# Seven block products of the gate and up projections by another set of sums, partial sums kept in PSUM

### What is the reference?

```python
D_MODEL, SEQ, DEPTH, DEC_BATCH, DEC_SEQ = 1024, 1024, 2, 8, 8      # T = 1024 + 8*8 = 1088 tokens
D_FF, CONV_W = 2816, 3                                             # 22 tiles of 128

def _conv_ffn(h, c0, w_gate, w_up, conv_w, conv_b, w_down):
    L = h.shape[1]
    g = h @ w_gate
    u = h @ w_up
    gg = jnp.concatenate([c0.astype(g.dtype), g], axis=1)
    c = conv_b + sum(gg[:, j:j + L] * conv_w[j] for j in range(CONV_W))
    y = (jax.nn.gelu(c, approximate=False) * u).astype(h.dtype) @ w_down
    return y, gg[:, L:]

# in each of the two layers, after the mixers and the memory attention:
        h = _rms_norm(x, W['norm_ffn_g'][l])
        ...
        y, c_new = _conv_ffn(h, c0, W['ffn_w_gate'][l], W['ffn_w_up'][l], W['ffn_conv_w'][l],
                             W['ffn_conv_b'][l], W['ffn_w_down'][l])
        out['conv'].append(c_new)
        x = x + y
```

### Which lines change?

The seven products are another set (Winograd's form of Strassen's method). Products 0, 2, 4 and 6 of a pair are accumulated by TensorE in one pair of banks, without clearing it between them, and product 5 is accumulated onto product 1; product 3 has its own banks. ScalarE copies the running sums after products 0, 1 and 2. VectorE adds each copy to a PSUM result, and most of its scalings read PSUM. GpSimd makes four sums of weight blocks in a pair, not five, two of them from an earlier sum, and takes the low parts in another order. The first tap of the convolution with its bias, and the copies of its edges, go from VectorE to ScalarE. The sums of activation halves, the places of buffers and the semaphores are changed to fit; the first four hidden tiles are split for the down projection before the last pair is done.

```diff
+    def onto(pe, out, stationary, moving, k, kt, opens, chained):
+
+        (sh, sl), (mh, ml) = stationary, moving
+        pe.matmul(out, sh, mh, start=(opens and k == 0), stop=False, skip_group_check=chained)
+        pe.matmul(out, sh, ml, start=False, stop=False, skip_group_check=chained)
+        return pe.matmul(out, sl, mh, start=False, stop=(k == kt - 1), skip_group_check=chained)
...
-COMBOS = ((1, 0, 1, 1, ALU.add), (1, 0, 0, 0, ALU.subtract), (0, 0), (1, 1), (0, 0, 0, 1, ALU.add), (0, 0, 1, 1, ALU.add), (0, 1, 1, 1, ALU.subtract))
-
...
 
 def _combo_source(g, p, m):
 
-    if len(COMBOS[m]) == 2:
-        return _quarter(g.PAIR_RAW[p % 2], *COMBOS[m])
-    return g.COMBO_SUM[m]
-
-
-def _add_combo(nc, g, p, m):
-
-    raw = g.PAIR_RAW[p % 2]
-    n0, k0, n1, k1, op = COMBOS[m]
-    return nc.gpsimd.tensor_tensor(g.COMBO_SUM[m], _quarter(raw, n0, k0), _quarter(raw, n1, k1), op)
+    return _quarter(g, p, *RAW_OF[m]) if m in RAW_OF else g.COMBO_SUM[m]
+
+
+def _add_combo(nc, g, p, s):
+
+    one, two, op, m = ((_quarter(g, p, 1, 0), _quarter(g, p, 1, 1), ALU.add, 1),
+                       (g.COMBO_SUM[1], _quarter(g, p, 0, 0), ALU.subtract, 2),
+                       (_quarter(g, p, 0, 0), _quarter(g, p, 1, 0), ALU.subtract, 4),
+                       (_quarter(g, p, 0, 1), g.COMBO_SUM[2], ALU.subtract, 5))[s - 1]
...
-    k0, h0, k1, h1, op = MIXES[b]
-    return dve.tensor_tensor(_mix_sum(g, b, j), _halved(g.X[:, k0 + j, :], h0), _halved(g.X[:, k1 + j, :], h1), op)
+    X = g.X
+    one, two, op = {4: (_halved(X[:, 4 + j, :], 1), _halved(X[:, j, :], 1), ALU.subtract),
+                    2: (_halved(X[:, j, :], 0), _mix_sum(g, 4, j), ALU.add),
+                    6: (_halved(X[:, 4 + j, :], 0), _mix_sum(g, 2, j), ALU.subtract)}[b]
+    return dve.tensor_tensor(_mix_sum(g, b, j), one, two, op)
+
...
-    def bank_pair(n):
-
-        s = (n + 2) % 4
+    def banks(p, m):
+
+        s = {1: 2, 5: 2, 3: 1}[m] if m in (1, 3, 5) else 3 * (p % 2)
         return PS[:, 2 * s:2 * s + 2, 0:HALF]
+
+    def drains(p, what):
+
+        gate, up = {"y": (1, 2), "cross": (2, 1), "z": (8, 4), "x": (9, 5)}[what]
+        return p // 2 * 14 + (9 + up if p % 2 else gate)
 
     def gain(t):
...
+
+                def done(n):
+                    pool.wait_ge(whole.sem, whole.at(n))
...
+                    pool.wait_ge(pair_in[p % 2].sem, pair_in[p % 2].at(16 * (p // 2 + 1)))
+                    done(q + 2)
+                    add(p, 1)
+                    done(q + 3)
+                    pool.wait_ge(added.sem, added.at(4 * p + 1))
+                    add(p, 2)
+                    lower(p, 1)
+                    lower(p, 3)
+                    done(q + 5)
+                    add(p, 3)
+                    lower(p, 4)
+                    done(q + 6)
+                    pool.wait_ge(added.sem, added.at(4 * p + 2))
+                    add(p, 4)
+                    lower(p, 2)
+                    lower(p, 5)
+                    lower(p, 6)
                 for c in range(DOWN):
...
                 def product(n):
                     p, m = n // 7, n % 7
-                    pe.wait_ge(made.sem, made.at(n + 1))
+                    pe.wait_ge(made.sem, made.at(7 * p + (MADE if p else MADE_FIRST)[m]))
+                    if p == 0 and m >= 2:
+                        pe.wait_ge(lowered.sem, lowered.at(12 + 4 * (m - 2)))
+                    if m == 0 and p >= 2:
+                        pe.wait_ge(drained.sem, drained.at(drains(p - 2, "x")))
+                    if m == 1 and p:
+                        pe.wait_ge(drained.sem, drained.at(drains(p - 1, "z")))
+                    if m == 2:
+                        pe.wait_ge(copied.sem, copied.at(3 * p + 1))
+                    if m == 3 and p:
+                        pe.wait_ge(drained.sem, drained.at(drains(p - 1, "y")))
                     if n == 3:
                         pe.wait_ge(rooted.sem, rooted.at(1))
-                    if p == 0 and m >= 2:
-                        pe.wait_ge(lowered.sem, lowered.at((15, 16, 20, 24, 28)[m - 2]))
-                    if n >= 4:
-                        q, k = (n - 4) // 7, (n - 4) % 7
-                        if k < 3:
-                            pe.wait_ge(copied.sem, copied.at(3 * q + k + 1))
-                        else:
-                            pe.wait_ge(drained.sem, drained.at(4 * q + k - 2))
-                    out = bank_pair(n)
+                    if m == 4:
+                        pe.wait_ge(copied.sem, copied.at(3 * p + 3))
+                    if m == 5:
+                        pe.wait_ge(copied.sem, copied.at(3 * p + 2))
+                    if m == 6:
+                        pe.wait_ge(drained.sem, drained.at(drains(p, "cross")))
+                    out = banks(p, m)
                     (wh, wl), (xh, xl) = g.RING[m], g.MIX[m]
                     for r in range(2):
                         a = slice(r * HALF, (r + 1) * HALF)
                         for k in range(4):
-                            last = g.pass_of(pe, out[:, r, :], (wh[:, k, :], wl[:, k, :]), (xh[:, k, a], xl[:, k, a]), k, 4)
+                            last = g.onto(pe, out[:, r, :], (wh[:, k, :], wl[:, k, :]), (xh[:, k, a], xl[:, k, a]), k, 4, m in (0, 1, 3), m != 3)
                     last.then_inc(whole.sem, 1)
                 for n in range(LAST):
...
-                def keep(p, m):
+                def lift(b, j):
+                    if b in (2, 4):
...
+
+                def keep(p, i):
                     if p:
-                        if m == 1:
-                            act.wait_ge(across_used.sem, across_used.at(p))
-                        else:
-                            act.wait_ge(drained.sem, drained.at(4 * (p - 1) + (1, 0, 2)[m]))
-                    act.wait_ge(whole.sem, whole.at(7 * p + m + 1))
-                    act.activation((T2, T6, T3)[m], bank_pair(7 * p + m), ACT.Copy).then_inc(copied.sem, 1)
+                        act.wait_ge(drained.sem, drained.at(drains(p - 1, ("y", "cross", "z")[i])))
+                    act.wait_ge(whole.sem, whole.at(7 * p + i + 1))
+                    act.activation((T1, T5, TU2)[i], banks(p, i), ACT.Copy).then_inc(copied.sem, 1)
+
+                def tap(f):
+                    G, C = GATE[f % 2], CONV[f % 2]
+                    SG, SC = G[:, 2 + SEQ:GW].rearrange("p (b t) -> p b t", t=2 + NS), C[:, SEQ:T].rearrange("p (b t) -> p b t", t=NS)
+                    act.wait_ge(drained.sem, drained.at(drains(f - f % 2, "zx"[f % 2])))
+                    act.activation(SG[:, :, 0:2], PAST[:, f, :].rearrange("p (b t) -> p b t", t=2), ACT.Copy).then_inc(tapped.sem, 1)
+                    act.activation(KEEP[:, f, 0:2], G[:, SEQ:SEQ + 2], ACT.Copy).then_inc(tapped.sem, 1)
+                    act.activation(KEEP[:, f, 2:18].rearrange("p (b t) -> p b t", t=2), SG[:, :, NS:NS + 2], ACT.Copy).then_inc(tapped.sem, 1)
+                    if f >= 2:
+                        act.wait_ge(stored_h.sem, stored_h.at(16 * (f - f % 2)))
+                    act.activation(C[:, 0:SEQ], G[:, 0:SEQ], ACT.Identity, scale=TAPS[:, f, 0:1], bias=TAPS[:, f, 3:4]).then_inc(tapped.sem, 1)
+                    act.wait_ge(tapped.sem, tapped.at(5 * f + 1))
+                    act.activation(SC, SG[:, :, 0:NS], ACT.Identity, scale=TAPS[:, f, 0:1], bias=TAPS[:, f, 3:4]).then_inc(tapped.sem, 1)
...
                 for p in range(PAIRS):
-                    for m in range(7):
-                        if m < 3 and not (p == 0 and m < 2):
-                            keep(p, m)
-                        raise_weights(7 * (p + 1) + m)
-                        if p % 2 and m == 4:
-                            for f in (p, p - 1):
-                                act.wait_ge(convolved.sem, convolved.at(2 * (p - 1) + 2 * (p - f + 1)))
-                                act.activation(CONV[f % 2], CONV[f % 2], ACT.Gelu).then_inc(gelued.sem, 1)
...
+                    up, final = p % 2, p == PAIRS - 1
+
+                    if p:
+                        keep(p, 0)
...
+                    raise_weights(p + 1, 0)
+                    if up:
+                        tap(p - 1)
+                    if p:
+                        keep(p, 1)
...
+                    if up:
+                        tap(p)
+                    raise_weights(p + 1, 1)
+                    if p:
+                        keep(p, 2)
...
+                    raise_weights(p + 1, 2)
+                    raise_weights(p + 1, 3)
+                    if up:
+                        gelu(p - 1)
+                    raise_weights(p + 1, 4)
+                    if up:
...
-                def part_products(p):
-                    n = 7 * p
-                    dve.wait_ge(copied.sem, copied.at(3 * p + 3))
-                    mid = mark(dve.tensor_tensor(MID, T3, T2, ALU.subtract))
-                    dve.wait_ge(whole.sem, whole.at(n + 4))
```

(191 more changed lines are left out.)

197 lines of the change are left out of this document (91 added, 106 removed).

### What does the profiler show before the change?

The page is one execution under the profiler, slowest core; times in us unless marked ns, Lnnn a source line. Parts: engine busy times, 40 slices in busy tenths (PEclk is TensorE's granted clock), DMA queues, the critical chain, the costliest instruction groups (busy, mean ns, idle before and its releaser), DMA issues. The chain is left out here.

```text
span 3376.7 us, 45419 instructions
## 1 busy us (share of the span) xinstructions
PE 2988.5 (89%) x19323; PEld 2847.4 (84%) x19323; DVE 2042.8 (60%) x2278; ACT 848.7 (25%) x1372; POOL 1468.4 (43%) x844
## 2 busy tenths in 40 slices
PE   7999999878888887999999998999978888887999
PEld 6989898868888887999998985798877888887999
DVE  4256653688878887324354446553688888888321
ACT  3101322542222222002211025422542222222000
POOL 2312431256666664443322232331256666664442
PEclk9989999989888888999998998999988888888999
DMA  3111324211111114321311120214211111114322
GB/s 116 44 39 47 99 63 144 87 39 65 51 65 51 65 51 159 98 82 51 96 32 33 43 66 15 91 57 147 83 45 65 51 65 51 65 52 150 101 87 81
DMA packets 245982, 243.92 MB, mean 72 GB/s; under 512 B 16350, under 2 KB 217438, under 8 KB 245790
## 3 DMA queue, kind: packets, MB, share of 16 engines
q1 hardware_dynamic: 230430, 212.17, 19.4%
q10 hardware_dynamic: 15360, 28.97, 2.6%
HBM read 191.42 MB, written 49.69 MB: 71 GB/s over the span
## 5 line engine op out<-in xcount | busy, mean ns | idle before, releaser
L346 PE MATMUL psum<-mix_hi,combo_hi 128*128 128x272 f32 x2464 | 755.0, 306 | 238.8 <-DVE residual L2563 188.6
L308 POOL TENSOR_TENSOR w_hi<-w_raw,one 128x1024 fp32r<-128x1024 f32 (+2 forms) x132 | 235.7, 1786 | 1264.8 <-PE psum L348 906.7
L347 PE MATMUL psum<-mix_lo,combo_hi 128*128 128x272 f32 x2464 | 749.4, 304 | 0.0
L348 PE MATMUL psum<-mix_hi,combo_lo 128*128 128x272 f32 x2464 | 747.8, 304 | 0.0
L346 PEld LDWEIGHTS psum<-mix_hi,combo_hi 128*128 128x128 f32 x2464 | 506.0, 205 | 250.0 <-issue 165.3
L346 PE MATMUL psum<-moving_hi,w_hi 128*128 128x384 f32 (+1 forms) x1776 | 602.5, 339 | 49.0 <-DVE moving_lo L363 17.8
L347 PE MATMUL psum<-moving_lo,w_hi 128*128 128x384 f32 (+1 forms) x1776 | 590.4, 332 | 0.0
L348 PE MATMUL psum<-moving_hi,w_lo 128*128 128x384 f32 (+1 forms) x1776 | 590.3, 332 | 0.0
L2163 POOL TENSOR_TENSOR combo_sum<-pair_raw 128x512 f32<-128x512 f32 x220 | 349.6, 1589 | 396.8 <-PE psum L348 366.2
L347 PEld LDWEIGHTS psum<-mix_lo,combo_hi 128*128 128x128 f32 x2464 | 504.5, 205 | 0.0
L348 PEld LDWEIGHTS psum<-mix_hi,combo_lo 128*128 128x128 f32 x2464 | 503.6, 204 | 0.0
(11 more groups left out here) (408 smaller groups left out, 4431.1 us busy)
## 6 DMA issues: line engine op xcount, KB each, us to landing
hidden<-residual SPq DMA_DIRECT2D x44, 544.0 KB, 3.7
hidden_raw<-hidden ACTq DMA_DIRECT2D x44, 544.0 KB, 3.6
pair_raw<-in_ffn_w_gate SPq DMA_DIRECT2D x22, 1024.0 KB, 5.1
pair_raw<-in_ffn_w_up SPq DMA_DIRECT2D x22, 1024.0 KB, 5.1
w_raw<-in_ffn_w_down SPq DMA_DIRECT2D x32, 448.0 KB, 3.6
out_yT<-residual SPq DMA_DIRECT2D x24, 544.0 KB, 2.7
residual<-out_yT SPq DMA_DIRECT2D x24, 544.0 KB, 6.5
w_raw<-in_od_w_in SPq DMA_DIRECT2D x22, 512.0 KB, 3.7
```

Source lines behind the costliest of these rows:

```text
L308: nc.gpsimd.tensor_tensor(hi, raw, ONE.to_broadcast([P, kt * P]), ALU.mult).then_inc(own.sem, 1)
L346: pe.matmul(out, sh, mh, start=(k == 0), stop=False)
L347: pe.matmul(out, sh, ml, start=False, stop=False)
L348: return pe.matmul(out, sl, mh, start=False, stop=(k == kt - 1))
```

### What were the times without the change?

| what | value |
|---|---|
| time, median of 3 | 3377.61 us (3376.49 to 3377.63) |
| profiled execution, its own time | 3378.49 us, span 3376.7 us |
| busy in the whole span | PE 89%, VectorE 60%, ScalarE 25%, GpSimd 43% |
| mean granted TensorE clock | 0.931 of full |
| matmuls over mixed halves (L346, L347, L348) | 2464 each, 306, 304 and 304 ns mean |
| TensorE idle before those of L346 | 238.8 us, 188.6 us of it ended by VectorE's L2563 |

### What was predicted before the run?

VectorE was taken to bound the gate and up stages, and TensorE after the change. 312 us gained, 20 us given back and perhaps 10 us gained at the down projection made about 300 us less: 3075 us, between 3045 and 3125 us.

### Did it help?

The edit saved 7.7% of the run time.

The changed kernel took 3117.97 us (median of 4 runs, 3111.35 to 3121.07) against 3377.62 us before: 0.9229 of the time, 95% interval 0.9213 to 0.9245, or 260 us less. The forecast was 3075 us, with a range of 3045 to 3125 us.

The account below looks back on a forecast made before the run.

Parts of the forecast that it names:

- VectorE sets the pace: Gate and up stages before the change: VectorE busy 172.7 of 200 us, TensorE 162.3; TensorE's waits cost 5.5 us a pair.
- a whole product of slack: TensorE's new waits, among them the cross sum before product 6: each has 3 us for an operation of about 0.7 us.
- the sums and the tap together: SBUF sums disappear or become 0.72 us PSUM operations, and the first tap leaves: some 13 us off VectorE in a pair.
- Stage bound by TensorE at 21.3 us a pair: Gate and up stages after the change: a product takes 3.0 us, a pair 21.3 us where it took 28.4.
- the half that was forecast: VectorE's work in a gate and up pair: about half of roughly 24 us is taken away.
- GpSimd's load was no obstacle: Gate and up pairs: GpSimd falls from 19 to about 17.5 us a pair, under TensorE's 21.3 us.
- the gain of 7.1 us in each of 44 pairs: Gate and up stages: 28.4 less 21.3 us a pair, times 44 pairs, 312 us.
- the 20 us given back: Taken off the 312 us gain for short leftover waits of TensorE and their slow clock.
- The gain where the down projection begins: Start of the down projection: perhaps 10 us gained.

### Why was the prediction right, and what it mis-sized?

**The main cause of the gain.** In the gate and up stages TensorE had to wait for VectorE, twice in two pairs of products, and ran at half its clock for a while behind each wait (granted clock 0.50 from 800.5 to 803 us of the kernel before, 1.00 from 804 to 810 us). The change took so much work off VectorE, between one result that TensorE waits for and the next, that the waits all but vanish. The stages of the two layers gave 260 us: 176 us of pauses and 84 us that slow matmuls had cost. The causal evidence is two runs. Leaving four of VectorE's sums (5.7 us of a pair) out of the old kernel, whose values are then not the full sums, with its bank order untouched, took it from 3372.6 to 3200.2 us. Putting six additions, 8.3 us, back into the changed kernel between the convolutions and the sum ahead of an up pair's last product took it from some 3118 to 3324.8 us. So VectorE's relief is shown for some two thirds of the gain in the old order, and shown to be needed in the new one; how the rest splits between further relief and the new order was not tried.

**"VectorE sets the pace" was right, but it is its longest stretch that counts, not its share.** The forecast argued from VectorE's busy time in a pair. The same six additions at the start of the gate pair cost nothing (3116.9 us), with VectorE busy 147 of 200 us; in the up pair, with VectorE busy only 123 of 200 us, they cost over 200 us. In two pairs VectorE's work was the same, 32.8 and 32.4 us; only its place differed. This is the timeline of the changed kernel without them, first VectorE's, then the one TensorE row with a wait in it:

```profile
858.59 0.73 DVE L2645 TENSOR_TENSOR psum<-psum,residual 128x544 f32<-128x544 f32 x1 [8.50 <-PE psum L357]
...
873.55 1.29 DVE L2678 SCALAR_TENSOR_TENSOR residual<-residual,constants 128x1024 f32<-128x1024 f32 x1 [5.29 <-ACT residual L2497]
...
884.34 0.72 DVE L2645 TENSOR_TENSOR psum<-psum,residual 128x544 f32<-128x544 f32 x1
885.09 0.73 DVE L2690 TENSOR_TENSOR psum<-psum,work_r 128x544 f32<-128x544 f32 x1
885.74 0.71 DVE L2651 TENSOR_TENSOR residual<-psum,residual 128x544 f32<-128x544 f32 x1
...
886.60 0.36 PE L355 MATMUL psum<-mix_hi,combo_hi 128*128 128x272 f32 x1 [1.05 <-DVE residual L2651]
```

VectorE is idle 8.5 us ahead of the gate pair's first sum and 5.3 us ahead of the convolutions. From 873.55 to 886.45 us it isn't idle, and TensorE waits for the end of that stretch, 1.05 us (1.34 us between the starts of two matmuls). VectorE's wait for ScalarE counts in it too: from the end of the gate pair's last product, at 867.5 us, to the end of the sum it is 18.9 us, and TensorE has six products of 3.0 us, 18 us, to do in that time. The forecast gave this sum a whole product of slack. That held in the gate pair; in the up pair VectorE comes to it late, from the convolutions, and this is the one wait that is left in steady work. In the old kernel such stretches were longer than the 12 us that four bank pairs give: here VectorE's own rows of the kernel before, from the sixth product's drain of a gate pair to its last product's drain, 15.8 us.

```profile
898.75 0.72 DVE L2552 TENSOR_TENSOR residual<-psum,residual 128x544 f32<-128x544 f32 x1 [2.35 <-PE psum L348]
...
900.52 1.81 DVE L2555 TENSOR_TENSOR residual<-residual 128x544 f32<-128x544 f32 x1
902.37 1.69 DVE L2557 TENSOR_TENSOR residual<-residual 128x544 f32<-128x544 f32 x1
...
912.61 1.28 DVE L2575 TENSOR_TENSOR residual<-residual,work_r 128x64 f32<-128x64 f32 x1
913.82 0.71 DVE L2563 TENSOR_TENSOR residual<-psum,residual 128x544 f32<-128x544 f32 x1
```

**What of the relief counted.** The forecast named the sums and the tap together. The sums count: without four of them the old kernel lost 172 us. The tap alone, moved to ScalarE in the old kernel, gave 39 us (3334.1 us); in the changed kernel it gives nothing, for with it back on VectorE the time was 3113.8 us. There VectorE does it in the 5.3 us in which it otherwise waits for ScalarE. So the effects don't add up, and the tap is no part of the gain as it stands. The Trainium skill ("Perfetto Trace Analysis", section "Optimizing Scalar/DVE Operations") says that moving work from VectorE to ScalarE may make sense if VectorE is saturated. The two runs agree: moving the tap gave 1.1% where VectorE was busy 84% of the time, and nothing in the changed kernel, where it is busy 70% with the tap on it. The old kernel with four sums fewer is still some 85 us slower than the changed one (0.9485 against 0.9229). The timelines show a candidate for it, the eight scalings of a gate pair, 9.9 us there and 3.8 us in the changed kernel, where five of them read PSUM. Another is the order of the banks: in the old kernel without the four sums TensorE's waits end with the drain of product 3 (the products of a pair are numbered 0 to 6), which product 0 of the next pair needs, and in the changed one no product needs that drain before the next pair's product 3. Neither was tried by itself.

**"Stage bound by TensorE at 21.3 us a pair" was nearly right.** In steady work a pair took 21.7 us: 21.0 us of matmuls at 0.125 us, and half of a pause of 1.34 us. VectorE's work fell from 24.0 to 12.8 us in a pair, by about the half that was forecast. That GpSimd's load was no obstacle held too: with one more operation in each pair but a stage's first, busy 154 of 200 us, the time was 3121.0 us.

**The term that was mis-sized is the gain of 7.1 us in each of 44 pairs.** The forecast took 7.1 us from a stretch in the middle of a stage, 312 us for 44 pairs, and gave back 20 us; the stages gave 260 us. The 20 pairs in the middle of a stage gained 6.55 us each (28.2 us, now 21.7), 262 us in two layers, and for these the 20 us given back were enough. The first and the last pair of a stage gained nothing. The last has no pause in either kernel and takes 21.0 us in both. The first took 42.6 us and takes 43.9 us, twice a steady pair. TensorE's pauses in it are 6.4, 1.6 to 3.0 and 10.8 us between starts; before, they were 8.1, 1.8 and 2.1 us, and 4.1 us right behind it. VectorE comes to the sums of products only after the low parts of the activation halves and the reciprocal for `INV`. Two lines of the changed kernel, of VectorE's timeline and of TensorE's waits from 690 to 740 us:

```profile
723.36 6.94 DVE L2619 RECIPROCAL work_r<-work_r 128x1088 f32<-128x1088 f32 x1
...
PE psum L355 <- DVE residual L2651: 10.4, 1, 10.4
```

So the longest wait of the pair, 10.4 us, is for the sum that the last product needs. In the old set three products lay between a product and the next need for its banks; here only product 5 lies between product 4 and the need for its sum. The stages gave 32 us less than forecast, the join to the down projection 3 us less, and the median of the four runs is 7 us above the profiled one (3111.4 us): together the 43 us by which the forecast was low.

**The gain where the down projection begins** was put at 10 us. The join became 7.9 us shorter in each layer, but the projection 4.4 us longer, so some 7 us are left. Groups of the changed kernel from 1192 to 1470 us show TensorE's idle time there:

```profile
L348 PE MATMUL psum<-hidden_hi,w_hi 128*128 128x384 f32 x352 | 119.7, 340 | 7.4 <-POOL w_lo L315 7.4
```

Of these 7.4 us, 5.1 us are the join itself, where the old kernel waited 13.0 us for the low parts of the last hidden tiles. The other 2.3 us are a wait for a later block of weights, 0.4 us in the old kernel, with some 20 more slow matmuls behind it. The join ends with the weights: the change requests the first of them after the fifth product of the last pair, where it was after the second. In the trace the request goes out at 1186.3 us, GpSimd is idle 18.0 us until the weights have landed at 1191.5 us, and TensorE starts when GpSimd has their low part, at 1197.3 us. What an earlier request would give was not tried.

### What carries over to other kernels?

Where one engine feeds on another through a few buffers, look in the timeline for the longest stretch of work between two operations that the feeding engine waits for, and compare it with what the buffers bridge. Waits of that engine for a third one lie in the stretch too. Work taken from the stretch counts for the wait, and again for the slow clock behind it where the wait all but goes; a wait that is only made shorter keeps its slow matmuls. Work moved into idle time costs nothing, even at a high load. And a gain per round read in the middle of a stage holds only for the rounds in the middle: count the first and the last rounds apart.

### What did the hardware show?

TensorE's clock followed its pauses. With one pause of 1.3 us in 43 us the granted clock was 1.00 (2.4 GHz); with one of 4.5 us in 48 us it was 0.96; with two of 4.3 and 5.6 or 7.2 us in 57 us it was 0.89, with spells at half (1.2 GHz) in which a matmul was spaced 0.23 us and not 0.125.

What a pause cost in clock hardly depended on its length. In the steady pairs of all eight kernels each pause of 3.2 to 9.9 us was followed by 12 to 27 slow matmuls, 1.3 to 2.9 us more than at full clock; behind those of 0.8 to 1.4 us the cost was 0.1 us. So moving the tap in the old kernel, which shortened pauses of 4.3 us to 3.2 us and removed none, gave back nothing of the clock.

VectorE's operations on two SBUF operands grew beside GpSimd's, small ones by about a whole operation of GpSimd. The same multiply-add over 128x64 took 0.28 us in the kernel before (L2592) and 1.32 us in the changed one (L2679). From 740 to 1200 us of both kernels, each of the 27 that overlapped no operation of GpSimd took 0.28 us, and each of the 49 that did took 1.28 to 1.39 us; most of GpSimd's operations in the changed kernel take 1.28 to 1.30 us. So a tap of 64 columns cost as much as one of 1024. Groups of the kernel before, 800 to 1200 us, then of the changed one, 700 to 1100 us:

```profile
L2592 DVE SCALAR_TENSOR_TENSOR residual<-residual,constants 128x64 f32<-128x64 f32 x14 | 3.9, 280 | 0.0
...
L2679 DVE SCALAR_TENSOR_TENSOR residual<-residual,constants 128x64 f32<-128x64 f32 x18 | 23.7, 1316 | 0.0
L2681 DVE SCALAR_TENSOR_TENSOR residual<-residual,constants 128x1024 f32<-128x1024 f32 x18 | 22.9, 1273 | 0.0
```

The Trainium skill ("SBUF — State Buffer", section "Who interferes with whom") says that a VectorE instruction with two SBUF inputs contends with a GpSimd instruction that reads SBUF. These rows agree, and so does the changed kernel's 0.73 us for additions with a PSUM operand. It fits as well that leaving out 11.4 us of VectorE's work in two pairs of the old kernel freed only 8.7 us, since its convolutions, more of them then beside GpSimd, took 5.9 us longer.
